# An 8-core hybrid decoder trunk: the conditioning product with its vectors stationary, in four column groups, two weights at a time

## The chip, the cores and the metric

The kernel runs on one Trainium2 chip as one program on all 8 cores. Each core has its own prompt of 2048 tokens and 16 of the 128 single-token samples. The cores exchange nothing. The metric is the device time of one launch in microseconds (us), that of the slowest core; lower is better.

## The reference

Four layers; in each the conditioning vectors give shift, scale and gate, and these modulate the tokens.

```python
def _layer(x, c, start, conv_prev, pool_prev, w_ada, b_ada, norm_g, w_in, ...):
    mod = jax.nn.silu(c) @ w_ada + b_ada                    # (N, 3 * 1024)
    shift, scale, gate = jnp.split(mod[:, None, :], 3, axis=-1)
    h = _rmsnorm(x, norm_g) * (1 + scale) + shift
    p = h @ w_in                                            # 1024 x 7680
    a_b, a_c, a_h, a_g, b_u, b_v, b_g, c_x, c_g, m_a, m_b, m_c = jnp.split(p, IN_SPLITS, axis=-1)
    ...                                                     # y_a: gated conv, y_b: spatial gate, y_c: pooling
    merged = (jax.nn.sigmoid(m_a) * (y_a @ w_branch[0])
              + jax.nn.sigmoid(m_b) * (y_b @ w_branch[1])
              + jax.nn.sigmoid(m_c) * (y_c @ w_branch[2]))
    x = x + gate * (merged @ w_out)
    return x, conv_new, pool_new, v_new
```

`c` has 17 rows per core: one for the prompt, 16 for the samples. Weights are bf16 on the chip, sums f32. The change concerns the line `mod = ...` alone.

## The kernel before, in words

**Layout.** Features lie on the 128 partitions, tokens along the free axis. `xT` holds the residual stream, `hT` the modulated input of one half (1024 tokens; half 1 has the 16 samples as well). Half 0 is cut into two token tiles of 512, half 1 into three of 384, 384 and 272.

**Order of work.** For each layer `l` and half `h` TensorE goes through the stages V (layer-norm input), A0 to A3 (conv branch), CX and CG (pooling branch, interleaved), UG0 and UG1 (spatial gate: `p_mx` products in two column groups, line 757, then the `p_u` and `p_g` projections), the merge (`p_gt` gate projection and `p_br` branch product, for 8 output blocks j, each token tile, each branch), and WO (output projection). Nearly all projections are in one helper at line 603. In the merge the branches come in the order A, C, B, so line 794 names `sb_yA`, `sb_yC`, `sb_yB`.

**The plan.** A class `Plan` walks the whole program once and numbers every event. `take` hands out PSUM banks and temporaries from rings; "side" is a ring of one bank. `use` gives each weight tile its place in the order of fills, `group` notes the last matmul group that reads it. There are no due times: the order of the calls is the order of the work.

**Weights.** All of them come in tiles of 128 x 4096 (32 blocks of 128 x 128, 1 MB in f32, cast to bf16 on the way). Four slots in SBUF (`NSLOT = 4`) are filled in the order of first use. GpSimd issues all fills at line 1516, each as soon as the tile four places earlier has been read for the last time:

```python
for k, f in sorted(self.P.fill.items(), key=lambda kv: kv[1]):
    if f >= NSLOT:
        e.wait_ge(*self.at(*self.P.fill_end[f - NSLOT]))
    ...
    e.dma_start(out=self.slots[f % NSLOT][:, :], in_=src).then_inc(self.w_in[f % NSLOT], 16)
```

Each unit (l, h) has 20 main tiles: V, A0 to A3, CX, CG, UG0, UG1, MRG0 to MRG8, WO0, WO1. In the merge block j takes 36 weight blocks in a row (per branch 8 of the gate and 4 of the branch), over both or all three token tiles. So the very first unit of the merge (j = 0, first token tile) reads blocks 0 to 31 from MRG0 and blocks 32 to 35, the branch product of B, from MRG1.

**The modulation** (`ada` on TensorE, line 612; `modulation` on VectorE, lines 1131 and 1134) has 6 weight tiles per layer: tiles 0 and 1 give the shift, 2 and 3 the scale, 4 and 5 the gate. A tile is 4 x 8 matmuls: a 128 x 128 weight block is stationary, the 17 vectors (`scb`) move, and the result lies in the side bank with features on partitions, as VectorE needs it. Layer 0's tiles 2, 3, 0, 1 are done at the start. The other 20 are laid between the stages by `ada_places`: behind A1 ("A"), behind the pooling branch ("C"), behind UG1 ("UG") and inside the merge, behind its unit number 3, 6 or 10 ("M3", "M6", "M10").

The touched functions and their callers:

Of the kernel before, what the change touches and what calls it, by code (L numbers as in the profile page):

```python
# [75 lines left out]
def ada_places(l, h, nl):  # L76

    if l == 0 and h == 0:
        at = {"A": (0, 4), "M3": (0, 5), "M6": (1, 0), "M10": (1, 1)}
    elif l == 0:  # L80
        at = {"A": (1, 2), "C": (1, 3), "UG": (1, 4), "M6": (1, 5)}
    else:
        at = {"A": (l + 1, 3 * h), "C": (l + 1, 3 * h + 1), "M6": (l + 1, 3 * h + 2)}
    return {k: v for k, v in at.items() if v[0] < nl}
# [43 lines left out]
class Plan:  # L128
# [84 lines left out]
    def ada(self, l, t):  # L213

        self.group("p_mod", (l, t), ("mod", l, t), (self.use("a", l, t),), ring="side")
        self.mark("mod", l, t)
# [206 lines left out]
class Prog:  # L423
# [37 lines left out]
    def slot(self, *k):  # L461
        return self.slots[self.P.fill[k] % NSLOT]
# [60 lines left out]
    def alloc(self):  # L523
# [22 lines left out]
        self.scb = sb("scb", [128, KC, N1], BF16)  # L546
# [13 lines left out]
        self.hs = sb("hs", [128, KC, NS])  # L560
# [10 lines left out]
        self.slots = [sb("slot%d" % i, [128, 4096], BF16) for i in range(NSLOT)]  # L571
# [19 lines left out]
    def pe(self, e):  # L591
# [14 lines left out]
        def ada(l, t):  # L606
            w = slot("a", l, t)
            bk = bank("p_mod", l, t, ring="side")
            e.wait_ge(*landed("a", l, t))
            for c in range(4):  # L610
                for kc in range(KC):
                    ins = e.matmul(bk[:, c * N1:(c + 1) * N1], w[:, (kc * 4 + c) * 128:(kc * 4 + c + 1) * 128], self.scb[:, kc, :],  # L612
                                   start=kc == 0, stop=kc == KC - 1)
            ins.then_inc(S["p_mod"], 1)
# [435 lines left out]
    def dve(self, e):  # L1050
# [55 lines left out]
        def scaled(l, h, ti, kc):  # L1106

            c0, n, n_p = TILES[h][ti]
            x0 = h * HALF + c0
            t = tile("tmp", "hx", l, h, ti, kc)  # L1110
            e.scalar_tensor_tensor(out=t[:, 0:n_p], in0=self.xT[:, kc, x0:x0 + n_p], scalar=self.gsP[:, kc:kc + 1], in1=self.rstd[:, c0:c0 + n_p],  # L1111
                                   op0=ALU.mult, op1=ALU.mult).then_inc(S["hx"], 1)
            if n > n_p and kc == KC - 1:
                step(e.tensor_tensor(out=self.hs[:, :, :], in0=self.xT[:, :, SEQ:SEQ + NS], in1=self.rstd[:, HALF:HW].unsqueeze(1).broadcast_to([128, KC, NS]),
                                     op=ALU.mult), "d_samp")
                step(e.tensor_tensor(out=self.hs[:, :, :], in0=self.hs[:, :, :], in1=self.gsS[:, :, :], op=ALU.mult), "d_samp")
                e.wait_ge(*at("p_gt", l, 0, KC - 1, len(TILES[0]) - 1, 2))
                e.tensor_tensor(out=self.hT[:, :, HALF:HW], in0=self.hs[:, :, :], in1=self.modT[:, l % 2, 0:8, 1:N1], op=ALU.add).then_inc(S["hs"], 1)

# [5 lines left out]
        def modulation(l, t):  # L1125

            bk = got("side", "p_mod", l, t)[:, 0:4 * N1].rearrange("p (a b) -> p a b", a=4)
            o = self.modT[:, l % 2, 4 * t:4 * t + 4, :]
            e.wait_ge(*at("p_mod", l, t))
            if t < 4:  # L1130
                e.tensor_tensor(out=o, in0=bk, in1=self.colsT[:, O_BA + l * 24 + 4 * t:O_BA + l * 24 + 4 * t + 4].unsqueeze(2).broadcast_to([128, 4, N1]),
                                op=ALU.add).then_inc(S["mod"], 1)
            else:
                e.scalar_tensor_tensor(out=o, in0=bk, scalar=0.5, in1=self.bah[:, l, 4 * t - 16:4 * t - 12].unsqueeze(2).broadcast_to([128, 4, N1]),
                                       op0=ALU.mult, op1=ALU.add).then_inc(S["mod"], 1)
            if t == 3:
                ng = self.colsT[:, O_NG + l * 8:O_NG + (l + 1) * 8]
                e.wait_ge(*at("mod", l, t))
                e.scalar_tensor_tensor(out=self.gsP[:, :], in0=self.modT[:, l % 2, 8:16, 0], scalar=1.0, in1=ng, op0=ALU.add, op1=ALU.mult)
                step(e.scalar_tensor_tensor(out=self.gsS[:, :, :], in0=self.modT[:, l % 2, 8:16, 1:N1], scalar=1.0,  # L1140
                                            in1=ng.unsqueeze(2).broadcast_to([128, 8, NS]), op0=ALU.add, op1=ALU.mult), "d_mod")


        cc, th = self.rings["tmp"][0][:, 0:KC * N1], self.rings["tmp"][1][:, 0:KC * N1]
        e.memset(self.ones[:, :], 1.0).then_inc(S["ones_set"], 1)
        for sm in self.rings["small"]:
            e.memset(sm[:, :], 1.0)
# [5 lines left out]
        e.tensor_scalar(out=self.scb[:, :, :].rearrange("p a b -> p (a b)"), in0=th, scalar1=0.5, scalar2=None, op0=ALU.mult).then_inc(S["scb"], 1)  # L1153
# [446 lines left out]
def _build_streams(w_ada, w_in, w_branch, w_out):  # L1600
# [3 lines left out]
    for l in range(L):  # L1604
        a4 = w_ada[l].reshape(8, 128, 24, 128).transpose(0, 2, 1, 3)
        bl = [a4[kc, 4 * t + c] for t in range(NT_ADA) for kc in range(8) for c in range(4)]
# [98 lines left out]
```

## Time and profile before

| | |
|---|---|
| median of 3 runs | 2746.35 us (2364.05 to 2758.99) |
| the profiled execution | 2366.26 us |
| its span, slowest core (core 3) | 2364.7 us; the eight cores 2355.7 to 2364.7 us |
| TensorE busy | 2320.6 us, 98% |
| VectorE busy | 1625.0 us, 69% |
| ScalarE busy | 856.6 us, 36% |
| DMA | 223.5 MB, mean 95 GB/s |
| weight fills | 160 main tiles, 24 modulation tiles |

The profiled execution is one run of the program, seen on its slowest core; times in the trace count from that core's first instruction. A matmul's recorded time is its latency: of a row of n the start times tell the pace. "PEclk" is the granted clock as a share of 2.4 GHz.

### The profile page before, as it was taken

What the parts mean: (1) busy time and instruction counts of PE and PEld (TensorE: products, weight loads), DVE (VectorE), ACT (ScalarE), POOL (GpSimd) and SP (SyncE); (2) the same over time, 40 slices, a digit from 0 to 9 for tenths busy, and PEclk for the clock granted to TensorE, in tenths of its full rate; (3) what the DMA queues carried; (4) which work ended last, traced back from release to release, by engine and by line L of the source; (5) the groups of instructions that cost most, each with busy time, mean ns of one, the idle gap of its engine ahead of it and who ended that gap; (6) DMA issues with size and microseconds to landing.
All of it is one profiled execution on the core that took longest, in us unless ns stands there. A gap on an engine that the chain in (4) does not pass through costs nothing.

```text
span 2364.7 us, 44165 instructions; the slowest of 8 cores (2355.7 to 2364.7 us)
## 1 busy us (share of the span) xinstructions
PE 2320.6 (98%) x14324; PEld 1298.2 (55%) x14324; DVE 1625.0 (69%) x3297; ACT 856.6 (36%) x1606; POOL 115.0 (5%) x209
## 2 busy tenths in 40 slices
PE   4999999999999999999999999999999999999998
PEld 1444446666544445666654444566664444466666
DVE  4775676866767667776676667776676766778776
ACT  3433232433324324343233333343323433334335
POOL 0000000000000000000000000000000000000002
PEclk7999999999999999999999999999999999999999
DMA  8774555654455344564444536365543333545344
GB/s 182 139 158 76 99 112 98 102 94 90 85 95 90 71 85 95 96 105 86 80 90 74 105 63 118 75 93 103 95 87 75 72 72 72 106 78 73 59 104 127
DMA packets 54718, 223.50 MB, mean 95 GB/s; under 512 B 15008, under 2 KB 23072, under 8 KB 30944
## 3 DMA queue, kind: packets, MB, share of 16 engines
q0 software_dynamic: 27216, 194.52, 46.8%
q1 hardware_dynamic: 27280, 26.15, 3.8%
q8 instruction: 122, 2.00, 0.4%
q14 instruction: 100, 0.82, 0.1%
HBM read 405.14 MB, written 12.00 MB: 176 GB/s over the span
## 4 chain that ended last, share of the span: by engine, by line
PE 93%; DVE 3%; DMA 2%; issue 1%; ACT 0%; DVEq 0%; SPq 0%; ACTq 0%; POOLq 0%
PE bk L603 63%; PE bk L794 14%; PE bk L812 8%; PE bk L686 5%; DMA sb_xT<-xp 1%; PE bk L840 1%; PE side L612 1%; PE bk L628 1%; PE bk L757 1%; DMA sb_slot<-wa 0%; DVE sb_tmp L1177 0%; DVE sb_pm L1185 0%; DVE sb_xT L1200 0%; DVE sb_tmp L1407 0%; DVE sb_tmp L1078 0%
## 5 line engine op out<-in xcount | busy, mean ns | idle before, releaser
L603 PE MATMUL bk<-sb_hT,sb_slot 128*128 128x512 bf16 (+2 forms) x8960 | 1658.3, 338 | 3.5 <-DVE sb_hT L1205 1.3
L603 PEld LDWEIGHTS bk<-sb_hT,sb_slot 128*128 128x128 bf16 x8960 | 872.5, 98 | 689.5 <-issue 9.3
L1007 ACT ACTIVATE sb_tmp<-bk 128x512 f32<-128x512 f32 (+2 forms) x480 | 246.9, 514 | 696.1 <-PE bk L603 632.0
L1407 DVE SCALAR_TENSOR_TENSOR sb_tmp<-sb_tmp,bk 128x512 f32<-128x512 f32 (+2 forms) x480 | 277.6, 583 | 299.5 <-PE bk L794 259.5
L812 PE MATMUL bk<-sb_mg,sb_slot 128*128 128x512 bf16 (+2 forms) x1088 | 196.3, 343 | 0.0
L1516 POOL DMA_DIRECT2D sb_slot<-wm x160 | 85.2, 533 | 1930.4 <-PE bk L603 1429.0
L812 PEld LDWEIGHTS bk<-sb_mg,sb_slot 128*128 128x128 bf16 x1088 | 106.4, 98 | 88.7
L960 ACT ACTIVATE sb_tmp<-sb_zbuf,sb_colsT 128x512 f32<-128x512 f32 (+2 forms) x80 | 58.2, 728 | 234.0 <-DVE sb_zbuf L1291 234.0
L794 PE MATMUL bk<-sb_yA,sb_slot 128*128 128x384 bf16 (+2 forms) x640 | 137.8, 338 | 0.0
L794 PE MATMUL bk<-sb_yC,sb_slot 128*128 128x384 bf16 (+2 forms) x640 | 137.8, 338 | 0.0
L794 PE MATMUL bk<-sb_yB,sb_slot 128*128 128x384 bf16 (+2 forms) x640 | 137.8, 338 | 0.0
L873 ACT ACTIVATE sb_hT<-sb_tmp,sb_modT 128x384 bf16<-128x384 f32 (+2 forms) x144 | 87.3, 626 | 116.8 <-DVE sb_tmp L1111 116.8
L686 PE MATMUL bk<-sb_slot,sb_hT 128*128 128x512 bf16 (+1 forms) x544 | 120.2, 379 | 0.0
L1414 DVE TENSOR_TENSOR sb_mg<-sb_tmp,sb_tmp 128x512 bf16<-128x512 f32 (+2 forms) x160 | 94.3, 589 | 29.4 <-DVE sb_tmp L1407 29.4
L1414 DVE TENSOR_TENSOR sb_tmp<-sb_tmp,sb_tmp 128x512 f32<-128x512 f32 (+2 forms) x160 | 94.2, 589 | 17.4 <-DVE sb_tmp L1407 0.9
L1458 DVE SCALAR_TENSOR_TENSOR sb_xT<-bk,sb_modT,sb_xT 128x512 f32<-128x512 f32 (+2 forms) x136 | 88.9, 655 | 22.6 <-PE bk L812 21.9
L1295 DVE SCALAR_TENSOR_TENSOR sb_tmp<-sb_zbuf,sb_colsT,sb_tmp 128x512 f32<-128x512 f32 (+2 forms) x80 | 51.5, 644 | 61.5 <-ACT sb_tmp L960 61.4
L794 PEld LDWEIGHTS bk<-sb_yB,sb_slot 128*128 128x128 bf16 x640 | 62.6, 98 | 49.1
L794 PEld LDWEIGHTS bk<-sb_yA,sb_slot 128*128 128x128 bf16 x640 | 62.6, 98 | 49.1
L794 PEld LDWEIGHTS bk<-sb_yC,sb_slot 128*128 128x128 bf16 x640 | 62.6, 98 | 49.1
L686 PEld LDWEIGHTS bk<-sb_slot,sb_hT 128*128 128x128 bf16 (+1 forms) x544 | 52.6, 97 | 64.7 <-issue 2.1
L1111 DVE SCALAR_TENSOR_TENSOR sb_tmp<-sb_xT,sb_gsP,sb_rstd 128x384 f32<-128x384 f32 (+2 forms) x144 | 87.4, 626 | 0.0
(162 smaller groups left out, 1752.2 us busy)
## 6 DMA issues: line engine op xcount, KB each, us to landing
sb_slot<-wm POOLq DMA_DIRECT2D x160, 1024.0 KB, 9.1
sb_slot<-wa POOLq DMA_DIRECT2D x24, 1024.0 KB, 8.8
yp<-sb_xT SPq DMA_DIRECT2D x4, 1024.0 KB, 10.0
sb_xT<-xp SPq DMA_DIRECT2D x3, 1024.0 KB, 30.6
sb_xT<-xp SPq DMA_DIRECT2D x2, 1536.0 KB, 25.2
sb_xT<-xp SPq DMA_DIRECT2D x1, 2048.0 KB, 10.5
sb_lnv<-lnv SPq DMA_DIRECT2D x8, 256.0 KB, 9.1
yp<-sb_xT SPq DMA_DIRECT2D x4, 512.0 KB, 3.2
```

The costliest lines, as they stand in the source:

```text
L603: ins = e.matmul(bk, weights(kc), self.hT[:, kc, c0:c0 + wd], start=kc == 0, stop=kc == KC - 1)
L686: ins = e.matmul(bk[0:rows, :], self.hT[:, kc, c0:c0 + rows], w[:, kc * 512:(kc + 1) * 512], start=kc == 0, stop=kc == KC - 1)
L794: ins = e.matmul(bk[:, 0:n], block(base + 8 + k4), self.yb[br][:, k4, c0:c0 + n], start=k4 == 0, stop=k4 == 3)
L812: ins = e.matmul(bk[:, 0:n], w[:, b * 128:(b + 1) * 128], self.mg[:, kc, c0:c0 + n], start=kc == 0, stop=kc == KC - 1)
L873: e.activation(out=self.hT[:, kc, c0:c0 + n_p], in_=got("tmp", "hx", l, h, ti, kc)[:, 0:n_p], func=AF.Identity, bias=self.modT[:, l % 2, k ...
L960: e.activation(out=acc[:, 0:n_p], in_=self.zbuf[m % 2][:, 2 + c0:2 + c0 + n_p], func=AF.Identity, bias=cb, scale=w2).then_inc(S["a_cv"], 1)
L1007: e.activation(out=gt[:, 0:n], in_=got("bank", "p_gt", *k)[:, 0:n], func=AF.Tanh, scale=0.5).then_inc(S["gt"], 1)
L1111: e.scalar_tensor_tensor(out=t[:, 0:n_p], in0=self.xT[:, kc, x0:x0 + n_p], scalar=self.gsP[:, kc:kc + 1], in1=self.rstd[:, c0:c0 + n_p], o ...
L1407: e.scalar_tensor_tensor(out=gt[:, 0:n], in0=gt[:, 0:n], scalar=1.0, in1=got("bank", "p_br", *k)[:, 0:n], op0=ALU.add, op1=ALU.mult).then_ ...
L1414: e.tensor_tensor(out=o, in0=acc[:, 0:n], in1=gt[:, 0:n], op=ALU.add).then_inc(S["mg"], 1)
L1458: e.scalar_tensor_tensor(out=self.xT[:, j, x0:x0 + n_p], in0=bk[:, 0:n_p], scalar=self.modT[:, l % 2, 16 + j, 0:1], in1=self.xT[:, j, x0:x ...
L1516: e.dma_start(out=self.slots[f % NSLOT][:, :], in_=src).then_inc(self.w_in[f % NSLOT], 16)
```

## The change

Three things change together. First the operands swap roles: the vectors, padded to 32 columns, are stationary, and weight columns move. Four matmuls with `tile_position=(0, q*32)` go to four column groups of the array and four partition ranges of the bank. For that the host orders a weight tile's columns so that VectorE's transpose of 32 x 32 squares puts every feature back on its partition. Second, two weight tiles are handled by one call (256 moving columns out of two slots), and `ada_places` puts these pairs behind UG1 (half 0: tiles 4 and 5 of the same layer; half 1: tiles 2 and 3 of the next) and behind A1 in half 1 (tiles 0 and 1 of the next); none is left inside the merge. The four at the start stay single. Third, VectorE transposes the bank into `modr` in SBUF and adds the bias from there; it frees the side bank after the transpose.

```diff
 def ada_places(l, h, nl):
-    if l == 0 and h == 0:
-        at = {"A": (0, 4), "M3": (0, 5), "M6": (1, 0), "M10": (1, 1)}
-    elif l == 0:
-        at = {"A": (1, 2), "C": (1, 3), "UG": (1, 4), "M6": (1, 5)}
+    if h == 0:
+        at = {"UG": (l, 4, 5)}
     else:
-        at = {"A": (l + 1, 3 * h), "C": (l + 1, 3 * h + 1), "M6": (l + 1, 3 * h + 2)}
+        at = {"A": (l + 1, 0, 1), "UG": (l + 1, 2, 3)}
     return {k: v for k, v in at.items() if v[0] < nl}
...
-    def ada(self, l, t):
-        self.group("p_mod", (l, t), ("mod", l, t), (self.use("a", l, t),), ring="side")
-        self.mark("mod", l, t)
+    def ada(self, l, *ts):
+        self.group("p_mod", (l, ts[0]), ("mod_t", l, ts[0]), tuple(self.use("a", l, t) for t in ts), ring="side")
+        self.mark("mod_t", l, ts[0])
+        for t in ts:
+            self.mark("mod", l, t)
...
+    def held(self, l, ts):
+        return sorted((self.P.fill[("a", l, t)] % NSLOT, t) for t in ts)
...
-        self.scb = sb("scb", [128, KC, N1], BF16)
+        self.scb = sb("scb", [128, KC, 32], BF16)
+        self.modr = sb("modr", [128, 256])
...
-        self.hs = sb("hs", [128, KC, NS])
+        self.hs = self.over("hs", [128, KC, NS], F32, "modr")
...
-        def ada(l, t):
-            w = slot("a", l, t)
-            bk = bank("p_mod", l, t, ring="side")
-            e.wait_ge(*landed("a", l, t))
-            for c in range(4):
-                for kc in range(KC):
-                    ins = e.matmul(bk[:, c * N1:(c + 1) * N1], w[:, (kc * 4 + c) * 128:(kc * 4 + c + 1) * 128], self.scb[:, kc, :],
-                                   start=kc == 0, stop=kc == KC - 1)
+        def ada(l, *ts):
+            bk = bank("p_mod", l, ts[0], ring="side")
+            for t in ts:
+                e.wait_ge(*landed("a", l, t))
+            at_slot = [i for i, t in self.held(l, ts)]
+            n = len(ts)
+            pitch = at_slot[-1] - at_slot[0] if n == 2 else 1
+            for kc in range(KC):
+                for q in range(4):
+                    c0 = (kc * 4 + q) * 128
+                    ins = e.matmul(bk[q * 32:(q + 1) * 32, 0:n * 128].rearrange("p (a b) -> p a b", a=n), self.scb[:, kc, :],
+                                   self.slab[:, at_slot[0]:at_slot[-1] + 1:pitch, c0:c0 + 128],
+                                   start=kc == 0, stop=kc == KC - 1, tile_position=(0, q * 32))
             ins.then_inc(S["p_mod"], 1)
...
                 e.tensor_tensor(out=self.hT[:, :, HALF:HW], in0=self.hs[:, :, :], in1=self.modT[:, l % 2, 0:8, 1:N1], op=ALU.add).then_inc(S["hs"], 1)
+                e.wait_ge(*at("hs", l))
...
+        def modulation(l, *ts):
+            n = len(ts)
+            e.wait_ge(*at("p_mod", l, ts[0]))
+            e.transpose(out=self.modr[:, 0:n * 128], in_=got("side", "p_mod", l, ts[0])[:, 0:n * 128]).then_inc(S["mod_t"], 1)
+            e.wait_ge(*at("mod_t", l, ts[0]))
+            place = {t: i for i, (s, t) in enumerate(self.held(l, ts))}
+            for t in ts:
+                raw = self.modr[:, place[t] * 128:(place[t] + 1) * 128].rearrange("p (c n) -> p c n", c=4)[:, :, 0:N1]
+                o = self.modT[:, l % 2, 4 * t:4 * t + 4, :]
...
+            e.wait_ge(*at("mod", l, ts[-1]))
...
+        e.memset(self.scb[:, :, N1:32], 0.0)
...
-        bl = [a4[kc, 4 * t + c] for t in range(NT_ADA) for kc in range(8) for c in range(4)]
+        bl = [np.concatenate([a4[kc, 4 * t + c][:, 32 * q:32 * q + 32] for c in range(4)], axis=1) for t in range(NT_ADA) for kc in range(8) for q in range(4)]
```

The adds that follow in `modulation` are those of before, with `raw` in place of the bank.

## Rows read from the trace of the kernel before

**Rows 1.** The page, section 1: busy time by engine.

```profile
PE 2320.6 (98%) x14324; PEld 1298.2 (55%) x14324; DVE 1625.0 (69%) x3297; ACT 856.6 (36%) x1606; POOL 115.0 (5%) x209
```

**Rows 2.** The page, section 4: the chain that ended last, shares.

```profile
PE 93%; DVE 3%; DMA 2%; issue 1%; ACT 0%; DVEq 0%; SPq 0%; ACTq 0%; POOLq 0%
PE bk L603 63%; PE bk L794 14%; PE bk L812 8%; PE bk L686 5%; DMA sb_xT<-xp 1%; PE bk L840 1%; PE side L612 1%; PE bk L628 1%; PE bk L757 1%; DMA sb_slot<-wa 0%; DVE sb_tmp L1177 0%; DVE sb_pm L1185 0%; DVE sb_xT L1200 0%; DVE sb_tmp L1407 0%; DVE sb_tmp L1078 0%
```

**Rows 3.** Waits, longest in total first: us in total, times, longest.

```profile
DVE sb_tmp L1407 <- PE bk L794: 259.5, 261, 1.9
...
PE bk L603 <- DVE sb_hT L1205: 1.3, 1, 1.3
...
PE side L612 <- DMA sb_slot<-wa: 0.7, 1, 0.7
```

**Rows 4.** Groups by shape, TensorE: busy us, mean ns.

```profile
L612 PE MATMUL side<-sb_scb,sb_slot 128*128 128x17 bf16 x768 | 23.1, 171 | 2.9 <-DVE sb_modT L1131 1.1 <-ACT sb_nwb L885 1.0 <-DMA sb_slot<-wa 0.7
```

**Rows 5.** Timeline of TensorE, first merge: start us, us.

```profile
211.72 0.96 PE L612 MATMUL side<-sb_scb,sb_slot 128*128 128x17 bf16 x32
212.53 0.81 PE L603 MATMUL bk<-sb_hT,sb_slot 128*128 128x512 bf16 x3
```

**Rows 6.** Timeline of TensorE, half 0: gate products, UG1, merge.

```profile
165.80 1.08 PE L757 MATMUL bk<-sb_wsT,sb_vb 128*64 128x128 bf16 x32
166.81 15.71 PE L603 MATMUL bk<-sb_hT,sb_slot 128*128 128x512 bf16 x72
182.36 1.03 PE L794 MATMUL bk<-sb_yA,sb_slot 128*128 128x512 bf16 x4
...
187.54 1.03 PE L794 MATMUL bk<-sb_yB,sb_slot 128*128 128x512 bf16 x4
```

**Rows 7.** Timeline of TensorE, half 1: start of the merge.

```profile
472.98 1.46 PE L603 MATMUL bk<-sb_hT,sb_slot 128*128 128x384 bf16 x8
...
478.18 0.81 PE L794 MATMUL bk<-sb_yB,sb_slot 128*128 128x384 bf16 x4
```

**Rows 8.** Timeline of GpSimd over the same UG0, UG1: fill issues.

```profile
166.41 0.53 POOL L1516 DMA_DIRECT2D sb_slot<-wm  x1 [14.63 <-PE bk L603]
181.35 0.53 POOL L1516 DMA_DIRECT2D sb_slot<-wa  x1 [14.41 <-PE bk L603]
```

**Rows 9.** The page, section 6: fills, median us to landing.

```profile
sb_slot<-wm POOLq DMA_DIRECT2D x160, 1024.0 KB, 9.1
sb_slot<-wa POOLq DMA_DIRECT2D x24, 1024.0 KB, 8.8
```

**Rows 10.** DMA issues from 225 to 228 us: us to landing.

```profile
sb_slot<-wa POOLq DMA_DIRECT2D x1, 1024.0 KB, 10.4
sb_slot<-wm POOLq DMA_DIRECT2D x1, 1024.0 KB, 15.1
```

**Rows 11.** DMA issues from 12.5 to 13 us.

```profile
sb_slot<-wa POOLq DMA_DIRECT2D x1, 1024.0 KB, 12.2
```

**Rows 12.** Groups by shape, VectorE, operations out of PSUM.

```profile
L1329 DVE SCALAR_TENSOR_TENSOR sb_biasP<-side,sb_colsT,sb_biasP 128x128 f32<-128x128 f32 x16 | 4.6, 345 | 1.4 <-DVE sb_zcarry L1305 1.3
...
L1086 DVE TENSOR_SCALAR sb_msb<-side 128x272 f32<-128x272 f32 x4 | 1.7, 434 | 0.0
```

**Rows 13.** Timeline of VectorE at the start.

```profile
43.79 0.22 DVE L1131 TENSOR_TENSOR sb_modT<-side,sb_colsT 128x68 f32<-128x68 f32 x1
44.12 0.17 DVE L1139 SCALAR_TENSOR_TENSOR sb_gsP<-sb_modT,sb_colsT 128x8 f32<-128x8 f32 x1
```

**Rows 14.** Windows, start: TensorE's busy time first, granted clock third last.

```profile
16.70:20.00 3.30, 0.67 (x3) 0.17 (x2) 1.44 (x3) 2.65 (x5) 0.00 (x0) 1.00 1.11 209
20.10:43.90 23.80, 9.20 (x80) 3.76 (x80) 8.44 (x16) 4.26 (x8) 1.06 (x2) 0.50 1.02 172
```

**Rows 15.** Timeline of TensorE at the start.

```profile
19.44 2.14 PE L621 MATMUL side<-sb_sq,sb_ones 128*128 128x512 bf16 x4 [2.48 <-ACT sb_sq L868]
...
37.72 1.00 PE L612 MATMUL side<-sb_scb,sb_slot 128*128 128x17 bf16 x32 [1.03 <-ACT sb_nwb L885]
```

More of the change, by code:

```diff
@@ L570, in alloc @@
         self.cxf = [self.over("cxf%d" % i, [128, 16 + HALF], F32, "yA", 4 * (16 + HALF) * i) for i in range(2)]
-        self.slots = [sb("slot%d" % i, [128, 4096], BF16) for i in range(NSLOT)]
+        self.slab = sb("slab", [128, NSLOT, 4096], BF16)
+        self.slots = [self.slab[:, i, :] for i in range(NSLOT)]
         self.vb = sb("vb", [128, 8, W], BF16)
@@ L1123, in final @@
             e.scalar_tensor_tensor(out=x, in0=x, scalar=col(O_FG + kc), in1=self.rstd[:, c0:c0 + n], op0=ALU.mult, op1=ALU.mult).then_inc(S["fy"], 1)
[L1125 to L1141, printed above, removed]
@@ new lines, in modulation @@
+        def modulation(l, *ts):
[7 more added lines that the diff above has]
+                o = self.modT[:, l % 2, 4 * t:4 * t + 4, :]
+                if t < 4:
+                    e.tensor_tensor(out=o, in0=raw, in1=self.colsT[:, O_BA + l * 24 + 4 * t:O_BA + l * 24 + 4 * t + 4].unsqueeze(2).broadcast_to([128, 4, N1]),
+                                    op=ALU.add).then_inc(S["mod"], 1)
+                else:
+                    e.scalar_tensor_tensor(out=o, in0=raw, scalar=0.5, in1=self.bah[:, l, 4 * t - 16:4 * t - 12].unsqueeze(2).broadcast_to([128, 4, N1]),
+                                           op0=ALU.mult, op1=ALU.add).then_inc(S["mod"], 1)
+                if t == 3:
+                    ng = self.colsT[:, O_NG + l * 8:O_NG + (l + 1) * 8]
+                    e.wait_ge(*at("mod", l, t))
+                    e.scalar_tensor_tensor(out=self.gsP[:, :], in0=self.modT[:, l % 2, 8:16, 0], scalar=1.0, in1=ng, op0=ALU.add, op1=ALU.mult)
+                    step(e.scalar_tensor_tensor(out=self.gsS[:, :, :], in0=self.modT[:, l % 2, 8:16, 1:N1], scalar=1.0,
+                                                in1=ng.unsqueeze(2).broadcast_to([128, 8, NS]), op0=ALU.add, op1=ALU.mult), "d_mod")
+            e.wait_ge(*at("mod", l, ts[-1]))
@@ L1152, in dve @@
         step(e.scalar_tensor_tensor(out=th, in0=th, scalar=1.0, in1=cc, op0=ALU.add, op1=ALU.mult), "d_start")
-        e.tensor_scalar(out=self.scb[:, :, :].rearrange("p a b -> p (a b)"), in0=th, scalar1=0.5, scalar2=None, op0=ALU.mult).then_inc(S["scb"], 1)
+        e.tensor_scalar(out=self.scb[:, :, 0:N1], in0=th.rearrange("p (a b) -> p a b", a=KC), scalar1=0.5, scalar2=None, op0=ALU.mult).then_inc(S["scb"], 1)
         e.wait_ge(*at("scb"))
```

## The prediction

> **What bounds the kernel now.** I read first the busy shares: TensorE is busy 98% of the span and the next engine, VectorE, 69% [rows 1]. Then the chain of work that ended last, where the reader should see that 93% of it is TensorE, nearly all in the projections and merge products, and that the modulation's own line has 1% [rows 2]. Then the list of waits: behind the first inputs no wait of TensorE is over 1.3 us in total, and one, of 0.7 us, is for a modulation weight [rows 3]. So from about 120 us on the kernel is a solid row of matmuls. Every us that an edit takes out of that row or puts into it moves the end by as much, and every us of VectorE, ScalarE and GpSimd is free until TensorE waits for it.
>
> **The matmuls removed.** The modulation is 768 matmuls of 17 columns, 23.1 us of busy time for 24 tiles [rows 4]. That is 0.96 us each with the last one's latency; in the row of work a tile's 32 of them stand between two rows of merge products, from 211.72 to 212.53 us: 0.81 us per tile, 25 ns per pair of weight load and matmul [rows 5]. Twenty of the 24 tiles lie in the solid row: 20 x 0.81 = **-16.2 us**. The one wait for a modulation weight, inside the first merge, goes with them: **-0.7 us** [rows 3]. Nothing else in the merge was late there, so the next thing after it is the next product.
>
> **The matmuls added.** Ten pairs take their place, each again 32 instructions, now with 32 stationary columns and 256 moving ones, four column groups side by side. The nearest rows are the spatial-gate products: two column groups, 128 moving columns, 32 of them in 1.01 us (165.80 to 166.81), 32 ns each [rows 6]. 512 columns take 0.216 us there (24 matmuls from 182.36 to 187.54), so 128 columns take 0.054 us, and one after the other 32 would need 1.7 us. Two groups therefore do run together, and reach 0.86 us plus some 0.15 us. Four groups with 256 columns have the same lower bound: 32 x 256 / 4 columns are 0.86 us. If they share as well I take 1.02 us per pair. The lower end is 0.81 us, since 32 instructions have nowhere gone faster [rows 5]. The upper end is all groups one after the other, 32 x 0.108 = 3.45 us. I take 1.02, as the rows show a concurrent column group and none that waited: 10 x 1.02 = **+10.2 us** (8.1 to 34.5).
>
> A rule speaks against that. The Trainium skill, TensorEngine Tiling (Array Packing), Key Properties, says that a change of tiling mode drains TensorE. The gate products change mode twice as well, and the 0.15 us above is all that this can have cost there, so the trace bears the rule out only as a small price; with a full 0.17 us latency for each of two changes, an estimate from the page TensorE: Matmul & The Clock Gate, Single matmul latency, the ten pairs would cost 3.4 us instead of 1.5 us for it and the sum would be 2 us higher.
>
> **The weight ring, which is where I see the loss.** Four slots take the weights in the order of use. A slot is refilled when its last matmul is done. Before, three main tiles were ahead of TensorE when it entered the merge. Now UG0, UG1, a, a stand in the four slots during UG1: MRG0 goes into UG0's slot in time, but **MRG1 can only start when UG1 ends**, and MRG2 and MRG3 when the modulation pair ends. The merge's first unit reads blocks 0 to 31 from MRG0 and blocks 32 to 35 from MRG1, and these are the first product of branch B. From the start of the merge that product is 5.18 + 1.73 = 6.9 us away in half 0 (187.54 less 182.36, and the eight gate matmuls before) [rows 6], and 5.20 us in half 1 (478.18 less 472.98) [rows 7].
>
> MRG1's landing: GpSimd's issue came 0.61 us after UG0's end at 165.80, and 0.72 us after UG1's (182.36 - 1.73 = 180.63) [rows 8]; I take 0.65. Weights take 9.1 and 8.8 us in the median to land, most of them alone [rows 9]; I take 8.8 for one alone. One with another issued 0.5 us behind it took 10.4 us and the second 15.1 us [rows 10], and the first of four 12.2 us, at the start with the input transfers beside it [rows 11]. MRG2 and MRG3 will be issued about 1.0 and 1.5 us behind MRG1, so the nearest row is 10.4. Landing is 0.65 + 10.4 = 11.05 us after UG1 ends. TensorE wants it after 1.0 (the pair) + 6.9 = 7.9 us in half 0 and 1.0 + 5.2 = 6.2 us in half 1: waits of 3.15 and 4.85 us. There are four such places in half 0 (layers 0 to 3) and three in half 1 (layers 0 to 2): 12.6 + 14.55 = **+27.2 us**. With 8.8 us for a landing it is 16.0 us, with 12.2 us 39.8 us. Behind that wait stand all further matmuls, and ScalarE and VectorE starve with them.
>
> At the other place, after A1 in half 1, the pair uses the slots of WO1 and V; A2 goes into A0's slot 14 us before it is read, A3, CX and CG are issued as A1 and the pair end and are first read 15, 29 and more us later. Nothing there is late: 0. The two tiles of a pair themselves are issued when CX and CG are done, 28 us or more before use, so the wait for both at once costs 0. SyncE's queue is not touched.
>
> **VectorE.** Each pair adds a transpose of 256 elements out of PSUM and a wait for its own result: 272 such elements took 0.43 us [rows 12], so some 0.55 us x 10. VectorE waited 259.5 us in total for the branch products [rows 3], and the merge's first product for it is 2.6 us away: 0, and about 5 us if that cover were gone. The second half's extra wait behind the sample rows is 0.1 us each and hidden. At the start VectorE is on the chain (scaled inputs, then the add at 43.79 us, then the gain [rows 13]). The single-tile modulations of tiles 2, 3 and 0 add three transposes of 128 elements, between the 0.22 us of 68 elements and 0.345 us of 128, say 0.3 us, plus 0.1 us until the next dependent one: **+1.2 us** (0 to 2). TensorE's part at the start has the same instruction count, 0.
>
> **The clock.** In the start TensorE's granted clock was 1.00 (2.4 GHz) over 16.7 to 20.0 us and 0.50 (1.2 GHz) from 20.1 to 43.9 us [rows 14]; before it fell, TensorE had stood idle for 2.48 us, and before it rose it had worked nearly without a break from 37.72 us, 6.3 us [rows 15]. Waits of 4.85 us are longer than that 2.48 us. If the clock falls in one and needs up to 6.3 us of work to come back, it costs up to 3.1 us; part of the low stretch lies in the wait itself, so I take 1.5 us for each of the three long waits: **+4.5 us**. The Trainium skill, TensorE: Matmul & The Clock Gate, HAM oscillation, says that gaps of waiting for DMA between bursts of matmuls send the clock to half; this trace has no such gap behind 120 us.
>
> **Sum**, against the profiled execution's own 2366.26 us: -16.2 - 0.7 + 10.2 + 27.2 + 1.2 + 4.5 = +26.2, so **2392 us**. That execution lies with the lowest of the three runs, 2364.05 us; the median, 2746.35 us, belongs to two executions 16% longer, which this profile doesn't explain. My number is for executions like the profiled one.
>
> **Rivals.**
> Clock stays up: the waits come but no fall follows: 2388 us. For it: they are short. Against: the fall after 2.48 us.
> Weights land as fast as alone: MRG1 is ahead in the queue, and might not feel the two behind: 16.0 us of waits, 2366.3 - 16.9 + 10.2 + 16.0 + 1.2 = 2377 us. Against it: rows 10.
> No new wait, on the other side: the merge finds MRG1 there, because the release or the landing is earlier than I see. Then only the matmuls count: 2366.3 - 16.9 + 10.2 + 1.2 = 2361 us, faster than before. It decides when MRG1 lands within 6.2 us of UG1's end; the medians are 9.1 and 8.8 us [rows 9].
> The column groups don't share: 3.45 us a pair. But TensorE then reaches MRG1 2.4 us later, and the waits shrink to 0.75 and 2.4 us, 10.2 us in all: 2366.3 - 16.9 + 34.5 + 10.2 + about 5 at the start = 2399 us.
> Larger waits: 12.2 us landings (+12.6), or the clock falls at all seven places at 3.1 us (+17): 2405 to 2409 us.
>
> **Chances.** Forecast 0.40, clock stays up 0.20, landings as alone 0.12, no new wait 0.08, no sharing 0.08, larger waits 0.12. The range leaves out the fast case and the tail above: 2372 to 2410 us. Two per cent, about what a measurement of this kernel can tell from no change, is 47 us: below 2319 or above 2414 us. No case reaches the first (0.01); the last two together could pass the second (0.05); within 0.94.
>
> **What would show it.** In the changed profile: a wait of TensorE for a main weight, seven times, 3 to 5 us, each at the first product of branch B in a merge; the pair's 32 matmuls in about 1.0 us; GpSimd's issue of MRG1 right after UG1; granted clock under 1.00 just behind the long waits; the first projection some 1 us later. I am wrong if TensorE has no wait for weights, if a pair takes over 1.5 us, or if a landing in these places is far from 10.4 us.

## The result and the profile after

| | kernel before | changed kernel |
|---|---|---|
| median of 6 runs | 2364.49 us | 2480.37 us |
| lowest, highest | 2363.72, 2758.99 us | 2388.29, 2824.8 us |
| ratio of comparable runs, 95% interval | 1 | 1.0112 [1.0097, 1.0127] |

Three of the six runs of the changed kernel, and two of the six of the kernel before, had one die or both at a lower granted clock for the whole run; the ratio leaves them out, and they are why the changed kernel's median is 2480 us. By the ratio the change costs 1.1%, +26.5 us, or 2391 us. The forecast of 2392 us meets that. It doesn't meet the median of 2480 us, which lies outside the forecast's range of 2372 to 2410 us.

The rows come from another execution of the same kernel, profiled in the run called after_again below: 2392.29 us, span 2390.8 us on core 3, the slowest. Its page, section 1, the first two lines of section 4, and of section 6 the two weight groups (median us to landing last):

```profile
PE 2327.1 (97%) x14004; PEld 1289.9 (54%) x14004; DVE 1630.2 (68%) x3312; ACT 856.5 (36%) x1606; POOL 115.0 (5%) x209
...
PE 91%; DMA 4%; DVE 3%; issue 1%; ACT 0%; DVEq 0%; SPq 0%; ACTq 0%; POOLq 0%
PE bk L608 62%; PE bk L804 13%; PE bk L822 8%; PE bk L696 5%; DMA sb_slab<-wm 3%; DMA sb_xT<-xp 1%; PE bk L850 1%; PE bk L638 1%; PE bk L767 0%; DVE sb_tmp L1194 0%; DVE sb_pm L1202 0%; PE side L621 0%; DVE sb_xT L1217 0%; DVE sb_small L1267 0%; DVE sb_tmp L1424 0%
...
sb_slab<-wm POOLq DMA_DIRECT2D x160, 1024.0 KB, 8.5
sb_slab<-wa POOLq DMA_DIRECT2D x24, 1024.0 KB, 8.8
```

A fill of a main weight now stands in the chain with 3%, where [rows 2] had none. The median landing didn't rise ([rows 9] has 9.1): a median over 160 fills says nothing of the seven that count. The waits of TensorE on this core (us in total, times, longest) name them:

```profile
PE side L631 <- ACT sb_sq L878: 24.3, 3, 14.3
PE bk L804 <- DMA sb_slab<-wm: 21.0, 7, 4.8
PE bk L608 <- DVE sb_hT L1222: 3.1, 1, 3.1
PE side L621 <- DVE sb_modr L1140: 1.2, 2, 0.7
```

The first line is the start, before any projection. The second, with main weights (`wm`) on the way, is what [rows 3] didn't have, seven waits at the merge product. The first of them, on TensorE's timeline behind UG1 of layer 0, half 0 (start us, us, and in brackets the idle time before and what ended it):

```profile
165.46 13.99 PE L608 MATMUL bk<-sb_hT,sb_slab 128*128 128x512 bf16 x64
179.37 1.06 PE L621 MATMUL side<-sb_slab,sb_scb 128*32 128x256 bf16 x32
180.36 1.90 PE L608 MATMUL bk<-sb_hT,sb_slab 128*128 128x512 bf16 x8
182.10 1.03 PE L804 MATMUL bk<-sb_yA,sb_slab 128*128 128x512 bf16 x4
...
185.55 1.89 PE L608 MATMUL bk<-sb_hT,sb_slab 128*128 128x512 bf16 x8
191.28 1.02 PE L804 MATMUL bk<-sb_yB,sb_slab 128*128 128x512 bf16 x4 [3.83 <-DMA sb_slab<-wm]
192.14 3.34 PE L608 MATMUL bk<-sb_hT,sb_slab 128*128 128x512 bf16 x8
```

Against [rows 6]: the pair stands where there was nothing, 0.99 us by the starts on both sides of it (179.37 to 180.36), and branch B's first product, which then followed at once, waits. GpSimd's issues over the same stretch, and then the DMA issue at 180 us with its time to landing:

```profile
165.06 0.53 POOL L1533 DMA_DIRECT2D sb_slab<-wm  x1 [14.63 <-PE bk L608]
179.99 0.53 POOL L1533 DMA_DIRECT2D sb_slab<-wm  x1 [14.40 <-PE bk L608]
180.99 1.05 POOL L1533 DMA_DIRECT2D sb_slab<-wm  x2 [0.47 <-PE side L621]
```

```profile
sb_slab<-wm POOLq DMA_DIRECT2D x1, 1024.0 KB, 11.2
```

MRG1 is issued 0.62 us after UG1's last product gives way to the pair, MRG2 and MRG3 1.0 and some 1.5 us behind it, and MRG1 lands 11.2 us later. In half 1 it is the same with a shorter way to the product:

```profile
474.66 1.06 PE L621 MATMUL side<-sb_slab,sb_scb 128*32 128x256 bf16 x32
475.65 1.47 PE L608 MATMUL bk<-sb_hT,sb_slab 128*128 128x384 bf16 x8
...
485.79 1.29 PE L804 MATMUL bk<-sb_yB,sb_slab 128*128 128x384 bf16 x4 [4.76 <-DMA sb_slab<-wm]
486.87 2.70 PE L608 MATMUL bk<-sb_hT,sb_slab 128*128 128x384 bf16 x8
```

Last the windows around the first wait (length; busy time of TensorE, its weight loads, VectorE, ScalarE, GpSimd; granted clock; DMA share; GB/s):

```profile
189.00:191.00 2.00, 0.00 (x0) 0.00 (x0) 0.00 (x0) 0.00 (x0) 0.00 (x0) 1.00 1.00 156
191.00:192.40 1.40, 1.12 (x6) 0.56 (x7) 0.00 (x0) 0.00 (x0) 0.00 (x0) 1.00 0.96 135
192.50:195.80 3.30, 3.30 (x10) 1.17 (x8) 2.79 (x9) 0.23 (x1) 0.00 (x0) 0.50 1.03 161
195.90:200.00 4.10, 4.10 (x21) 1.86 (x19) 1.61 (x3) 1.69 (x4) 0.00 (x0) 1.00 1.00 154
```

TensorE and VectorE stand still for the whole wait. Here the clock is still at 2.4 GHz when work resumes and falls to 1.2 GHz a microsecond later, for 3.4 us. The price is in the timeline above: 3.34 us for eight 512-column matmuls that otherwise take 1.90 us.

### The profile page after: what moved, and what is told of

The parts are those of the page before. It is cut to its first block, busy times and chain, and to the rows that moved or that the text cites. A ratio compares the mean times of both kernels' runs of the same rounds, so it can differ in the third digit from the quotient of the medians.

```text
span 2565.5 us, 43423 instructions; the slowest of 8 cores (2374.9 to 2565.5 us)
## 1 busy us (share of the span) xinstructions
PE 2500.2 (97%) x13875; PEld 1340.9 (52%) x14004; DVE 1636.3 (64%) x3312; ACT 862.0 (34%) x1606; POOL 115.2 (4%) x209
## 4 chain that ended last, share of the span: by engine, by line
PE 94%; DMA 3%; DVE 1%; issue 1%; ACT 0%; DVEq 0%; SPq 0%; ACTq 0%; POOLq 0%
PE bk L608 64%; PE bk L804 14%; PE bk L822 8%; PE bk L696 5%; DMA sb_slab<-wm 2%; PE bk L850 1%; DMA sb_xT<-xp 1%; PE bk L638 1%; PE bk L767 1%; PE side L621 0%; DVE sb_xT L1217 0%; DVE sb_tmp L1424 0%; DVE sb_tmp L1088 0%; ACT sb_tmp L1004 0%; PE side L839 0%
## 5 line engine op out<-in xcount | busy, mean ns | idle before, releaser
L608 PE MATMUL bk<-sb_hT,sb_slab 128*128 128x384 bf16 (+2 forms) x8872 | 1782.8, 356 | 10.4 <-DVE sb_hT L1222 2.8
L608 PEld LDWEIGHTS bk<-sb_hT,sb_slab 128*128 128x128 bf16 x8960 | 909.1, 102 | 787.2 <-issue 288.0
L822 PE MATMUL bk<-sb_mg,sb_slab 128*128 128x512 bf16 (+2 forms) x1080 | 213.6, 363 | 0.6
L1533 POOL DMA_DIRECT2D sb_slab<-wm x160 | 85.3, 534 | 2072.9 <-PE bk L608 1535.5
L822 PEld LDWEIGHTS bk<-sb_mg,sb_slab 128*128 128x128 bf16 x1088 | 111.4, 102 | 101.7 <-issue 39.4
L804 PE MATMUL bk<-sb_yB,sb_slab 128*128 128x512 bf16 (+2 forms) x639 | 148.2, 358 | 15.1 <-DMA sb_slab<-wm 14.8
L804 PE MATMUL bk<-sb_yA,sb_slab 128*128 128x512 bf16 (+2 forms) x635 | 148.4, 358 | 0.4
L804 PE MATMUL bk<-sb_yC,sb_slab 128*128 128x512 bf16 (+2 forms) x636 | 146.6, 355 | 0.4
L696 PE MATMUL bk<-sb_slab,sb_hT 128*128 128x512 bf16 (+1 forms) x529 | 131.4, 408 | 1.0
L804 PEld LDWEIGHTS bk<-sb_yA,sb_slab 128*128 128x128 bf16 x640 | 65.7, 103 | 56.7 <-issue 21.7
```

What stands on the lines that cost most here:

```text
L608: ins = e.matmul(bk, weights(kc), self.hT[:, kc, c0:c0 + wd], start=kc == 0, stop=kc == KC - 1)
L696: ins = e.matmul(bk[0:rows, :], self.hT[:, kc, c0:c0 + rows], w[:, kc * 512:(kc + 1) * 512], start=kc == 0, stop=kc == KC - 1)
L804: ins = e.matmul(bk[:, 0:n], block(base + 8 + k4), self.yb[br][:, k4, c0:c0 + n], start=k4 == 0, stop=k4 == 3)
L822: ins = e.matmul(bk[:, 0:n], w[:, b * 128:(b + 1) * 128], self.mg[:, kc, c0:c0 + n], start=kc == 0, stop=kc == KC - 1)
```

## The experiments

Each kernel differs from the changed kernel by the edit shown. Its ratio is that of comparable runs to the kernel before, timed on the same chip, with the 95% interval, and its time is the mean of its comparable runs. Rows are from one profiled execution, of the core that is named. A core's times count from its own first instruction, so a distance between two cores holds only if both begin together, which no trace shows. A fill has 1 MB as it lands in bf16, and 2 MB in f32 in HBM.

### after_again: the changed kernel once more

> The changed kernel once more, as the yardstick for the others. Both theories: about 2391 us, 1.011 of the kernel before. A profile with TensorE's granted clock undisturbed should show seven waits for a main weight at the first product of branch B, some 20 us in all on the slowest core and 12 to 14 us on the faster core of each pair, and a clock of 0.5 for 3 to 7 us behind three or four of them.

1.011 [1.0096, 1.0124], 2390.8 us. Core 3's seven waits are 21.0 us and its clock falls five times, 20.5 us low in all. But the cores aren't alike. Core 2, whose span is 14.3 us shorter, waits less:

```profile
PE bk L804 <- DMA sb_slab<-wm: 13.4, 7, 4.0
```

Its first place, GpSimd's issue of MRG1 and TensorE's product:

```profile
177.79 0.53 POOL L1533 DMA_DIRECT2D sb_slab<-wm  x1 [14.41 <-PE bk L608]
```

```profile
185.48 1.02 PE L804 MATMUL bk<-sb_yB,sb_slab 128*128 128x512 bf16 x4 [0.24 <-DMA sb_slab<-wm]
```

The same fill, with the same two behind it, is there after 7.7 us on core 2 and after 11.3 us on core 3. Cores 0/1, 2/3, 4/5 and 6/7 show the same: by its own count one of the two issues this fill 2 to 5 us earlier and has it after 7.4 to 7.7 us, the other after 9.9 to 11.2 us. In the kernel before it is so already: for the two fills of [rows 10], 10.4 and 15.1 us on core 3, core 2, 3 us ahead, shows

```profile
sb_slot<-wa POOLq DMA_DIRECT2D x1, 1024.0 KB, 8.1
sb_slot<-wm POOLq DMA_DIRECT2D x1, 1024.0 KB, 15.0
```

So the row that I took for "one with another behind it" was of a core that follows. Core 3's seven landings are 11.2, 10.4, 9.3, 9.5, 8.9, 8.5 and 9.4 us. Core 2's are 7.6, 7.8, 7.7, 9.2, 8.9, 9.6 and 8.7 us. The two cores drift from 2 us to 13 us apart, and the difference goes, but the core ahead loses what it had.

Core 0 of the same execution tells what the clock costs. It waits as long as core 3:

```profile
PE bk L804 <- DMA sb_slab<-wm: 21.7, 7, 4.7
```

But behind these waits its clock falls only twice, 6.8 us low in all, and its span is 2383.4 us where core 3's is 2390.8 us. The seven merges take 25.7 us longer than undisturbed ones on core 0 and 31.5 us longer on core 3: 5.8 us for 13.7 us more at half clock.

### old_places: the new matmuls, in the places of before, one tile at a time

```diff
-    if h == 0:
-        at = {"UG": (l, 4, 5)}
+    if l == 0 and h == 0:
+        at = {"A": (0, 4), "M3": (0, 5), "M6": (1, 0), "M10": (1, 1)}
+    elif l == 0:
+        at = {"A": (1, 2), "C": (1, 3), "UG": (1, 4), "M6": (1, 5)}
     else:
-        at = {"A": (l + 1, 0, 1), "UG": (l + 1, 2, 3)}
+        at = {"A": (l + 1, 3 * h), "C": (l + 1, 3 * h + 1), "M6": (l + 1, 3 * h + 2)}
```

> The new matmuls and the transpose by VectorE, but one tile at a time, at the places of the kernel before, inside the merge too. Theory 1 (late weights: the pair behind UG1 holds two of the four slots, so MRG1 comes late): the waits are gone; 20 calls of some 0.95 us in place of 0.81 us give +2.8 us, the start +1 us: 1.001 to 1.003 of before, and no wait for a main weight. Theory 2 (the cost lies in the new operations: column groups, mode changes, VectorE's transposes): 1.011 or more, as twice as many calls are made.

1.0018 [1.0009, 1.0028], 2369.1 us. No core has a wait for a main weight; core 3 has one of 1.5 us for a modulation weight, and four for VectorE's `sb_mixed`, 2.5 us in all. Nearly all of the 1.1% goes with the pairs and their places; which of the two it is, old_matmuls and behind_ug0 tell, which keep the pairs.

### old_matmuls: the new places, with the weights stationary as before

> The new places, two tiles per call, but with the weights stationary and the bias added straight out of PSUM as before. Theory 1 (late weights): a pair takes 1.62 us in place of 1.0 us, the seven waits are 0.6 us shorter each: 1.010 to 1.012 of before, the seven waits still there. Theory 2 (the new operations): back to 1.000 or below.

1.0123 [1.0106, 1.0139], 2393.7 us. All of the loss is there without the column groups and the transpose; on core 2

```profile
PE bk L800 <- DMA sb_slab<-wm: 21.8, 7, 4.4
```

The new form of matmul seems worth 3 us by this pair of kernels, within their intervals. But the pair isn't fit to price it: a longer call here shortens the wait behind it. behind_ug0 and its sister below do it better.

### mrg2_behind: MRG2 and MRG3 issued only when MRG1 has landed

```diff
+            if k[0] == "m" and k[3] == T_MRG + 2 and "UG" in ada_places(k[1], k[2], self.nl):
+                g = self.P.fill[("m", k[1], k[2], T_MRG + 1)]
+                e.wait_ge(self.w_in[g % NSLOT], 16 * (g // NSLOT + 1))
```

> The changed kernel, but GpSimd issues MRG2 only when MRG1 has landed, at the seven places. If the two fills issued behind MRG1 on its own core slow it (my prediction: 10.4 us in place of 8.8), all cores land it in 8 to 8.8 us, the waits shrink by 1 us each: 1.007 to 1.009. If the slow landings come from the other core of the pair, whose fills overlap, MRG1 still takes 9.5 to 10.5 us on one core of each pair and the ratio stays near 1.010; MRG2 and MRG3 are read 20 us later and should not be late in either case.

1.007 [1.0045, 1.0095], 2380.8 us: where the first theory put it, though the interval nearly reaches the second. A core that is ahead in its pair, and the slowest core, of another pair:

```profile
PE bk L804 <- DMA sb_slab<-wm: 7.8, 7, 2.2
```

```profile
PE bk L804 <- DMA sb_slab<-wm: 17.6, 7, 4.0
```

The first is core 1, where MRG1 lands in 7.6 to 7.8 us each time; the second is core 2, where it lands in 7.8 and 7.7 us at the first two places and in 9.5 to 9.7 us at the other five. Holding the two fills back is worth about 10 us of the 26 by the ratios. But it was done on all cores, so it takes the neighbour's MRG2 and MRG3 out of the way as well as the own ones. The rows of the cores ahead part the two. Core 2 of after_again, with both fills behind MRG1, and core 1 here, with none, at the first place:

```profile
sb_slab<-wm POOLq DMA_DIRECT2D x1, 1024.0 KB, 7.6
```

```profile
sb_slab<-wm POOLq DMA_DIRECT2D x1, 1024.0 KB, 7.6
```

The core's own two fills did not slow MRG1 there. The cores that follow had it after 9.9 to 11.2 us in after_again and after 7.8 to 8.9 us here. That fits fills of the other core in the way; a run with one core of a pair idle would be needed to show it.

### filler: idle matmuls while TensorE waits

```diff
+                        if t == T_MRG + 1 and "UG" in places:
+                            side = self.rings["side"][0][:, :].rearrange("p (a b) -> p a b", a=4)
+                            e.wait_ge(*at("mod_t", *places["UG"][:2]))
+                            for _ in range(6 if h == 0 else 12):
+                                e.matmul(side, self.ones[:, :], self.ones[:, :].unsqueeze(1).broadcast_to([128, 4, 128]), start=True, stop=True)
```

> The changed kernel with 6 (half 0) or 12 (half 1) idle matmuls of 512 columns on the side bank put where TensorE waits for MRG1, 1.3 and 2.6 us at full clock; their product is not used. They fill a wait that is there anyway. If the clock's falls behind the long waits cost what I think (on the slowest core 17 to 20 us at half clock, part of it in the wait itself: 5 to 8 us), the granted clock stays up and the time goes to 1.007 to 1.009 of before. If the falls cost nothing beyond the wait, it stays at 1.011.

1.0103 [1.0086, 1.0121], 2388.3 us. By time it can't be told from 1.011. By the trace of core 3 the clock falls twice, 6.8 us low, in place of five times and 20.5 us; the first place now reads

```profile
186.57 1.46 PE L791 MATMUL side<-sb_ones 128*128 128x512 bf16 x6
190.18 1.02 PE L809 MATMUL bk<-sb_yB,sb_slab 128*128 128x512 bf16 x4 [2.16 <-DMA sb_slab<-wm]
191.04 1.89 PE L608 MATMUL bk<-sb_hT,sb_slab 128*128 128x512 bf16 x8
```

and the eight matmuls behind it take 1.89 us. From the first projection to the last, core 3 took 2299.1 us, and 2303.6 us in after_again: 4.5 us less, where 13.7 us fewer at half clock could give back up to 6.9 us. The landings differ too: at the third, fourth and fifth place MRG1 came 0.6 to 1.7 us later than in after_again. So filler shows that fewer falls come when the waits are filled, and prices them only roughly; cores 0 and 3 of after_again do that better.

### conv_places: pairs behind A1 in half 0, behind A0 and A2 in half 1

```diff
-        at = {"UG": (l, 4, 5)}
+        at = {"A1": (l, 4, 5)}
     else:
-        at = {"A": (l + 1, 0, 1), "UG": (l + 1, 2, 3)}
+        at = {"A0": (l + 1, 0, 1), "A2": (l + 1, 2, 3)}
...
-                    if m == 1 and "A" in places:
-                        ada(*places["A"])
+                    if "A%d" % m in places:
+                        ada(*places["A%d" % m])
```

> The new matmuls in pairs, but at places where nothing near is waiting for a slot: half 0 behind A1 (tiles 4 and 5), half 1 behind A0 (0 and 1) and behind A2 (2 and 3). Theory 1 (late weights): no wait for weights is left, only the matmuls count: -16.9 + 9.9 + 1.2 us, 2360 us, 0.997 to 0.998 of before. Theory 2 (the new operations): 1.011 still.

1.0002 [0.9992, 1.0011], 2365.0 us: the merge's waits are gone, but the gain that I expected isn't there. Left over are short waits behind the pair after A2, on five of the eight cores, 0.4 to 3.0 us in total (on core 2, the slowest, 2.29 and 0.70 us), and a pair costs 1.09 us here by its neighbours' starts. From the first layer's V to the start of the last WO TensorE took 2242.3 us on core 3, and 2244.6 us in the kernel before: 2.3 us less, which the start and, on core 2, the waits take back. The wait on core 2:

```profile
PE bk L607 <- DMA sb_slab<-wm: 3.0, 2, 2.3
```

### spread, spread_old_matmuls: one of half 1's pairs inside the merge

```diff
-        at = {"UG": (l, 4, 5)}
+        at = {"A1": (l, 4, 5)}
     else:
-        at = {"A": (l + 1, 0, 1), "UG": (l + 1, 2, 3)}
+        at = {"A1": (l + 1, 0, 1), "M12": (l + 1, 2, 3)}
...
-                    if m == 1 and "A" in places:
-                        ada(*places["A"])
+                    if "A%d" % m in places:
+                        ada(*places["A%d" % m])
```

> The new matmuls in pairs, half 0 behind A1 (tiles 4, 5), half 1 behind A1 (0, 1) and behind unit 12 of the merge (2, 3), so that no three fills stand close together. With the pairs behind A0 and A2 there were up to three waits of 0.7 to 2.3 us for A3, whose fill came behind three others while the DMA engines were busy without a break. If those are why that kernel gained nothing, this one has no wait for a main weight and gains what its matmuls save: ten pairs of 1.0 us for twenty tiles of 0.81 us, less some 1 us at the start, 0.997 to 0.998 of before. The rival: the transposes and waits that VectorE got eat the gain, 1.000 again, with no wait for weights in the trace.

> The same places with the weights stationary and no transpose. If only the pace of the matmuls differs, ten pairs take 1.62 us in place of 1.0 us, 6 us more than the same places with column groups, less 1 us at the start that is not lost: 0.999 to 1.000 of before. If VectorE's transposes eat what the matmuls save, the two kernels are equal.

1.0205 [1.0181, 1.023], 2412 us (two comparable runs only), and with the old matmuls 1.0275 [1.0219, 1.033], 2427 us. I was wrong in both. On core 1 of spread:

```profile
PE bk L803 <- DMA sb_slab<-wm: 20.5, 3, 7.3
PE bk L607 <- DMA sb_slab<-wm: 14.8, 3, 5.6
PE side L620 <- DMA sb_slab<-wa: 3.9, 3, 1.9
```

Two slots held by a pair leave two for the merge. The pair ends at 540.5 us, but GpSimd issues the fills in the order of use, and the next two wait for main tiles that are still being read, one block j after the other over all token tiles:

```profile
549.42 0.53 POOL L1532 DMA_DIRECT2D sb_slab<-wm  x1 [18.37 <-PE bk L607]
572.78 1.78 POOL L1532 DMA_DIRECT2D sb_slab<-wm  x3 [22.83 <-PE bk L803]
```

So the pair's two slots stand empty until 572.78 us, and TensorE waits for the tile issued at 549.42 us and again for the first of the three: two long waits, with a short one for the pair itself, per merge. The kernel before put single tiles there and lost 0.7 us in all on its slowest core [rows 3].

### behind_ug0, behind_ug0_old_matmuls: the pair one weight earlier

```diff
-        at = {"UG": (l, 4, 5)}
+        at = {"U0": (l, 4, 5)}
     else:
-        at = {"A": (l + 1, 0, 1), "UG": (l + 1, 2, 3)}
+        at = {"A": (l + 1, 0, 1), "U0": (l + 1, 2, 3)}
...
+                    if pair == 0 and "U0" in places:
+                        ada(*places["U0"])
```

The plan, from which GpSimd takes the order of fills, and VectorE's program place the pair at the same point.

> The changed kernel with one edit of place: the pairs that stood behind UG1 stand behind UG0, the other pair stays behind A1. Then MRG0, MRG1 and MRG2 are issued when UG0 and the pair end, and UG1's 14 us and the first 5 to 7 us of the merge lie ahead of MRG1's first product. Late weights: no wait for a weight is left, the clock doesn't fall, and what is left is the matmuls' gain less the start, 0.997 to 0.998 of before. Rival: three fills together, as in the kernel with pairs behind A0 and A2, make UG1's successor late again, one or two waits of 1 to 2 us per unit, 1.000 to 1.003. Second rival: VectorE is close behind TensorE in the spatial gate, and its 1 us for the pair there is passed on, 1.001 to 1.003.

> The same places with the weights stationary, no transpose. What the column groups are worth: a pair takes 1.62 us in place of some 1.05 us, ten times, less some 1 us at the start: 4.5 us slower than its sister, 0.999 to 1.000 of before. If the operands' swap is worth nothing, the two are equal.

0.9993 [0.9983, 1.0003], 2363.3 us, and 1.0008 [0.9986, 1.003], 2367.3 us. The same pair moved some 16 us earlier frees MRG1's slot while UG1 is still to be worked through. GpSimd's issues on core 3:

```profile
163.38 0.53 POOL L1539 DMA_DIRECT2D sb_slab<-wm  x1 [14.63 <-PE bk L610]
164.38 1.05 POOL L1539 DMA_DIRECT2D sb_slab<-wm  x2 [0.47 <-PE side L623]
179.30 0.53 POOL L1539 DMA_DIRECT2D sb_slab<-wm  x1 [13.87 <-PE bk L610]
```

The first is MRG0's, into UG0's slot; MRG1 and MRG2 follow at 164.38 us, where the changed kernel issued them from 180 us on; only MRG3 waits for UG1's end. Between the first layer's V and the last WO no wait for a weight and no fall of the clock is left on any core. New is a small one, on core 3:

```profile
PE bk L610 <- DVE sb_mixed L1393: 1.8, 5, 0.5
```

VectorE does the pair's transpose and adds in the middle of the gate units, and TensorE waits for its next unit; the sister without the transpose has 0.2 us of it. From the first layer's V to the end of the last WO, TensorE takes 2273.2 to 2273.4 us on the eight cores, and 2276.1 to 2276.4 us in the sister. By the traces the new form is worth 3.0 us here, which the two ratios can't tell apart.

### ug0_late_transpose: behind_ug0, with VectorE's part only behind UG1

TensorE's program and the plan are those of behind_ug0. VectorE's part, against the changed kernel:

```diff
-                if "UG" in places:
-                    modulation(*places["UG"])
+                if "U0" in places:
+                    modulation(*places["U0"])
```

> The kernel with pairs behind UG0, 0.9993 of before, gained 3 us where its matmuls alone should give 6. Its trace has no wait for weights, but TensorE waits five times, 1.8 us in all, for VectorE's result of the next gate product, and in half 1 the stretches through UG0, UG1 and the pair are some 1.2 us longer than in the sister without column groups once the pair itself is taken off. Here TensorE does the pair behind UG0, but VectorE transposes it and adds the bias only behind UG1, when its gate work is done. If VectorE's new work is what takes the rest, these stretches lose 0.8 to 1.2 us in each of three units, and the kernel goes to 0.997 to 0.998 of before. If it is something else (the column groups' mode changes), it stays at 0.999.

**0.9983 [0.9973, 0.9992]**, 2360.4 us against 2365.1 us: the only version whose interval lies below the kernel before, by 0.2%. On core 5, its slowest, the head of the waits has no DMA in it and 0.2 us of the wait for the mixed units:

```profile
PE side L633 <- ACT sb_sq L882: 25.7, 3, 13.9
PE bk L610 <- DVE sb_hT L1226: 2.2, 1, 2.2
PE side L623 <- DVE sb_modr L1144: 1.5, 2, 0.8
...
PE bk L610 <- DVE sb_mixed L1393: 0.2, 1, 0.2
```

From the first layer's V to the end of the last WO TensorE takes 2271.1 to 2271.6 us on seven cores (core 6, with one wait of 0.75 us for a weight, 2272.2 us): 2.0 us less than in behind_ug0, and about as much as the wait for VectorE was.

## Where the prediction was right, and where it was wrong

The main step, that the pair behind UG1 makes MRG1 late, was right, and the experiments show it from both sides: the waits come with the places (old_places has none, old_matmuls has all seven) and go when the pair is one weight earlier. The forecast's +26.2 us meets the measured +26.5 us of the comparable runs, but partly by luck, as two of its terms were off in opposite directions; and the number failed for the runs as a whole. The terms, one by one:

- **Waits for MRG1**: predicted 27.2 us, measured 21.0 us on the slowest core, some 22 us with the tail of the matmul before each. The term was mis-sized. I gave every place the landing of 10.4 us; measured were 11.2 us in the first and 8.5 to 10.4 us in the others, 9.6 us in the mean. My reason for 10.4 us, the two fills issued behind MRG1, failed: with both behind it MRG1 landed in 7.6 us in the first place on core 2, where my rival "weights land as fast as alone" held for the first three places; but the slowest core sets the time. The row I chose showed one fill on a following core, and I didn't compare it with the same fill on another core. What slows the following core is not isolated; mrg2_behind fits fills of the other core.
- **The clock**: predicted 4.5 us for three long waits, measured about 9 on core 3. It fell five times there, 20.5 us low in all, and a short wait sufficed, one of 2.09 us at 1940 us. But length alone doesn't decide: on core 0 no fall followed a wait of 3.50 us. From a merge's first product of A to its last branch product an undisturbed one takes 122.82 us in half 0 and 126.29 us in half 1 (behind_ug0). The seven of core 3 took 31.5 us more; less 22 for the waits that leaves some 9.4 us, and the same sum for core 0 leaves 3 us. On the slowest core this term was too small by about as much as the one above was too large, and the total is right partly because the two cancel.
- **The pair**: predicted 1.02 us each, 10.2 in all; measured 0.99 us behind UG1 and 1.09 us beside the projections of A1, 10 to 11 us. The column groups do share, and the pair stands 0.13 to 0.23 us above the 0.86 us that its columns need. The Trainium skill, TensorEngine Tiling (Array Packing), Key Properties, says that a change of mode drains TensorE: the trace leaves at most these 0.13 to 0.23 us a pair for it, and the sum with two full latencies, 2 us higher for the ten, is excluded. The ten pairs' 320 matmuls and the single tiles' 128, by shape (busy us, mean ns with the latency), and the transpose:

```profile
L621 PE MATMUL side<-sb_slab,sb_scb 128*32 128x256 bf16 x320 | 10.6, 274 | 0.0
L621 PE MATMUL side<-sb_slab,sb_scb 128*32 128x128 bf16 x128 | 3.3, 265 | 2.2 <-DVE sb_modr L1140 1.2 <-ACT sb_nwb L895 1.0
```

```profile
L1140 DVE STREAM_TRANSPOSE sb_modr<-side 128x256 f32<-128x256 f32 x10 | 4.4, 439 | 0.0
```

- **The matmuls removed**, -16.2 us: not measured by itself, but with the pairs. From the first layer's V to the end of the last WO the kernel before takes 2276.0 to 2276.2 us on the four cores that wait for no weight, and ug0_late_transpose, without the weight waits and nearly without VectorE's, 2271.1 to 2271.6 us: 4.8 us less. The terms give 16.2 less the ten pairs' 10 to 11, so 5 to 6 us; up to 1.5 us stays open.
- **VectorE**: 0.44 us a transpose, where I had 0.55 with the wait. Hidden behind UG1, as predicted. In behind_ug0, where that cover is gone, it shows: TensorE waits 1.8 us, and 0.2 us once VectorE's part is back behind UG1. The intervals of the two overlap, 0.9993 [0.9983, 1.0003] and 0.9983 [0.9973, 0.9992]; by the traces the row is 2.0 us shorter.
- **The start**: predicted +1.2 us. The wait for the first normalized input is 3.1 us on core 3 in place of 1.3 us [rows 3]. It varies by core, 2.0 to 3.1 us on seven cores of after_again and at most 1.9 us in the kernel before, so some 1 to 2 us.
- **No wait at the other place** (behind A1 in half 1): right.

What failed is the number as a statement about the runs. The step that failed was "That execution lies with the lowest of the three runs [...] My number is for executions like the profiled one." Two of the three times that I had were 16% above it. I saw that and kept a range of 2372 to 2410 us, which holds every comparable run but not the recorded median of 2480 us: with half of the executions in the upper group, the median of six falls between the two. A median of a few runs is then as much a matter of how many fall on which side as of the change, and a range for it would have had to say so. I had no term for it: three of the six executions took 2567 to 2825 us. What decides how often an execution is of that kind stays open: no run here isolates it.

## What to carry to other kernels

With a ring of few weight slots, an extra tile is priced by which fill it delays: count, for each place, how far ahead of its first use the next fill can be issued, and put the extra tiles where a full weight of work follows (one weight earlier was worth 28 us here, the form of the matmuls 3 to 5 us). Ask for the landing on more than one core before taking it into a sum, and where the shown times fall in two groups, let the range speak of both.

## What the runs showed of the hardware

- The same 1 MB fill with two behind it landed in 7.6 us on one core of a pair and in 11.2 us on the other, which issued it 2 us later by its own count. When the two were 12 to 13 us apart it took 8.5 to 9.6 us on both. That they share a path is an inference; it wasn't tried with one core of a pair idle.
- At the first place the core's own two fills behind it changed nothing: 7.6 us with them (core 2, after_again) and 7.6 us without (core 1, mrg2_behind).
- In a row otherwise 97% busy, the granted clock of core 3 went from 2.4 to 1.2 GHz behind or in waits of 2.09, 2.91, 3.83, 3.85 and 4.76 us, for 3.4 us each and 6.8 us in one case, and not behind waits of 1.55 and 2.00 us. On core 0 it did not fall behind a wait of 3.50 us. 13.7 us more at 1.2 GHz cost 5.8 us over the seven merges.
- 32 matmuls of 32 stationary and 256 moving columns in four column groups take 0.99 to 1.09 us, 31 to 34 ns each.
